# Two layers of a hybrid transformer: the token mixers of the latent blocks are moved into slots between the expert gathers

### Which function is being tuned?

```python
def token_mixers(p, attn_o, ..., w_out):
    zg = p[..., QKV_WIDTH:QKV_WIDTH + 2 * GMLP_WIDTH]
    zc = p[..., QKV_WIDTH + 2 * GMLP_WIDTH:]
    y_g = chunk_gmlp(zg, gmlp_ln_g, gmlp_ln_b, gmlp_w_s, gmlp_b_s)
    y_c = conformer_conv(zc, conv_w_dw, conv_b_dw, conv_ln_g, conv_ln_b, conv_w_pw, conv_b_pw)
    return jnp.concatenate([attn_o, y_g, y_c], axis=-1) @ w_out

# peer_ffn, for a block xb of 128 tokens
        q = (xb @ w_q).reshape(T, PEER_HEADS, 2, PEER_QDIM // 2)
        s = jnp.einsum('thpd,hpkd->thpk', q, sub_keys, preferred_element_type=jnp.float32)
        s_top, i_top = lax.top_k(s, PEER_TOPK)
        ...
        act = jax.nn.gelu(jnp.einsum('thkd,td->thk', u_tab[experts], xb))
        w = (gate * act).astype(xb.dtype)
        return jnp.einsum('thk,thkd->td', w, v_tab[experts])

# each layer
        p_lat = modulate(x_lat, sh1, sc1) @ w_in[l]
        p_ctx = modulate(x_ctx, csh1, csc1) @ w_in[l]
        k_c, v_c = attn_keys_values(p_ctx, k_norm_g[l])          # context reads context alone
        ...
        o_lat = blocked_attention(q_l, k_all, v_all)             # latents read latents and context
        y_lat = token_mixers(p_lat, o_lat, *mix_params)
        x_lat_new = layer_norm(ALPHA * x_lat + g1 * y_lat, ln1_g[l], ln1_b[l])
        f_lat = peer_ffn(modulate(x_lat_new, sh2, sc2), peer_w_q[l], peer_sub_keys[l], peer_u[l], peer_v[l])
        x_lat_new = layer_norm(ALPHA * x_lat_new + g2 * f_lat, ln2_g[l], ln2_b[l])
```

### Which lines change?

The phases are gone: every part of a layer is a stage that a list places ahead of the gathers (FRONT) or beside them (BESIDE). New kinds are I (projection, norms, rotation, gating and spatial MLP of the named blocks), T (taps), C (the rest of the convolution), L and K (small weights, sub keys); two stages in one tuple advance together, and ("W", l, (g,)) waits until head g. Ahead of layer 0's gathers stand only the context blocks' stages and the modulation; the latent blocks' projection, taps, convolution and all of their attention run in slots. Layer 1's projection of the context and of the first three latent blocks runs beside layer 0's gathers, so that the fourth block's projection, one block's attention, the taps and the convolution of all four and the output projection of one are left between the layers. Before, the output projection and the queries of two blocks were grouped there.

A head has 8 slots instead of 4, each beside 2 pairs of rows. Stage I projects 256 columns at a time; a full I loads 7 chunks of 1 MB and runs for blocks 4-5 and 0-3 of layer 0 and for blocks 0-1, 2 and 3 of layer 1 (blocks 4-5 there take one chunk). The two query chunks are each loaded as four copies with runs of 256 bytes. Layer 1 has three F stages and three G stages of 4 and 8 chunks, before two of each. Chunks of layer 0's front go through a ring of four buffers, all others through a ring of two.

```diff
-QUARTER = TOPK // 4
+EIGHTH = TOPK // 8
...
-FIRST_D = [list(range(NLAT, NB)) + [0], [0, 1]]
-FIRST_F = [[0, 1], [0, 1]]
-STAGES = [[("G", [0, 1]), ("D", [1, 2, 3]), ("F", [2]), ("G", [2]), ("F", [3, 4, 5]), ("G", [3, 4, 5]), ("M", [])],
-          [("G", [0, 1]), ("D", [2, 3]), ("F", [2, 3]), ("G", [2, 3])]]
...
+FRONT = [[("M", 0, (0, MFIRST)), ("L", 0, ()), ("I", 0, (4, 5)), (("D", 0, (4, 5)), ("M", 0, (MFIRST, BMC)), ("T", 0, (4, 5))),
+          ("C", 0, (4, 5)), ("K", 0, ()), ("F", 0, (0, 1))],
+         [("I", 1, (3,)), (("D", 1, (0,)), ("T", 1, (0, 1, 2, 3))), ("C", 1, (0, 1, 2, 3)), ("K", 1, ()), ("F", 1, (0,))]]
+BESIDE = [[("G", 0, (0, 1)), ("I", 0, (0, 1, 2, 3)), (("D", 0, (0,)), ("T", 0, (0, 1, 2, 3))), ("C", 0, (0, 1, 2, 3)), ("F", 0, (2,)), ("G", 0, (2,)),
+           ("D", 0, (1, 2, 3)), ("W", 0, (18,)), ("F", 0, (3, 4, 5)), ("G", 0, (3, 4, 5)), ("M", 1, (0, BMC)), ("L", 1, ()), ("I", 1, (4, 5)),
+           ("W", 0, (37,)), ("I", 1, (0, 1)), ("W", 0, (45,)), ("I", 1, (2,))],
+          [("G", 1, (0,)), ("D", 1, (1,)), ("F", 1, (1,)), ("G", 1, (1,)), ("D", 1, (2, 3)), ("F", 1, (2, 3)), ("G", 1, (2, 3))]]
...
+    def plan(self):
+
+        n = self.n
+        at = {k: c * n for c, k in enumerate(self.kinds)}
+        items = []
+        for k, f in at.items():
+            for j in range(n):
+                if k in ("kv", "q0", "q1"):
+                    items.append((6 + f + j, 0, k, j))
+                if k == "gv":
+                    items.append((7 + f + j, 1, "gm", j))
+                    items.append((9 + f + j, 2, "yt", j))
+                if k == "g":
+                    items.append((6 + f + j, 3, "gt", j))
+        self.first = at
+        self.items = sorted(items)
+        self.slots = max(x[0] for x in self.items) + 2
...
+        place_of, uses = {}, {}
+        for s in every:
+            for c in range(s.chunks()):
+                pre = s.front and s.layer == 0
+                kind = "pre" if pre else "w2"
+                nth = uses.get(kind, 0)
+                uses[kind] = nth + 1
+                slot = nth % (WP if pre else 2)
+                loads = 16
+                if s.kind == "M" and s.layer:
+                    loads = 32
+                if s.kind == "I" and s.kinds[c][0] == "q":
+                    loads = 64
+                value = uses.get((kind, slot), 0) + loads
+                uses[(kind, slot)] = value
+                place_of[(s.chunk, c)] = (kind, nth, slot, value)
...
+        def staged(parts, table, clock):
+
+            for part in parts:
+                group = [table[s.kind](s) for s in (part if isinstance(part, tuple) else (part,)) if s.kind != "W"]
+                if not isinstance(part, tuple) and part.kind == "W":
+                    while clock[0] < part.members[0]:
+                        yield
+                while group:
+                    left = []
+                    for slot in group:
+                        if next(slot, "end") != "end":
+                            left.append(slot)
+                    group = left
+                    if group:
+                        yield
...
+                if s.kind == "I":
+                    w = a["w_in"][s.layer]
+                    k = s.kinds[c]
+                    if k[0] == "q":
+                        for j in range(2):
+                            for g in range(NKV):
+                                h = g * REP + 2 * int(k[1]) + j
+                                part = slice((j * NKV + g) * HD, (j * NKV + g + 1) * HD)
+                                sp.dma_start(dst[:, :, part], w[:, h * HD:(h + 1) * HD].rearrange("(k p) n -> p k n", p=P)).then_inc(ready, 16)
+                        return
+                    at = {"kv": AW, "u": QKV, "gv": QKV + GW, "a": QKV + 2 * GW, "g": QKV + 2 * GW + CW}[k]
+                    sp.dma_start(dst, w[:, at:at + BW].rearrange("(k p) n -> p k n", p=P)).then_inc(ready, 16)
+                    return
+                src = (a["w_out"] if s.kind == "F" else a["peer_w_q"])[s.layer]
...
+            def projected(s):
+                n = s.n
+                psum_free(s)
+
+                def piece(f):
+                    c, j = divmod(f, n)
+                    w = weights(s, c)
+                    pe.wait_ge(*S.of(s, "i_he", j + 1))
+                    if f >= 4:
+                        pe.wait_ge(*S.of(s, "i_ev", f - 3))
                     for k in range(KD):
-                        mm = pe.matmul(PS[0:2, i % 2, :], cond[:, :, k], w[:, k, :], start=(k == 0), stop=(k == KD - 1))
-                    mm.then_inc(S["mod_mm"], 1)
...
+            def taps(s):
+                n = s.n * P
+                ctx_stream = s.members[0] >= NLAT
+                t0 = 0 if ctx_stream else s.members[0] * P
+                earlier(dve, s, "i_mm", "i_ta", "lw_ev", "ph_h", "c_pw")
+                done = [0, 0]
+                todo = [(tap, c) for tap in range(TAPS) for c in range(2)]
+                share = -(-len(todo) // TAP_SLOTS)
+                for i in range(TAP_SLOTS):
+                    for tap, c in todo[i * share:(i + 1) * share]:
+                        src, acc = cin[:, c, t0 + tap:t0 + tap + n], cacc[:, c, 0:n]
+                        at = GROUPS + c * (TAPS + 2)
+                        wcol = cols[:, at + tap:at + tap + 1]
+                        if tap == 0:
+                            ins = dve.tensor_scalar(acc, src, wcol, cols[:, at + TAPS:at + TAPS + 1], ALU.mult, ALU.add)
+                        else:
+                            ch.need(done[c])
+                            ins = dve.scalar_tensor_tensor(acc, src, wcol, acc, ALU.mult, ALU.add)
+                        if (tap, c) == todo[-1]:
+                            ins.then_inc(S["t_end"], 1)
+                        else:
+                            done[c] = ch.post(ins)
+                    yield
...
-                extra = beside()
+                    dve.tensor_tensor(X[:, t, :], X[:, t, :], lrows[:, 3, :], ALU.add).then_inc(S["ep"], 1)
+                    dve.wait_ge(*S.at(layer, "ep", p + 1))
+
+                extra = staged(beside[layer], table, clock)
                 for _ in range(PRE[layer]):
                     next(extra, None)
                 for g in range(AHEAD):
                     best_experts(g)
                 for g in range(heads + LAG):
+                    clock[0] = g
                     ended = (g - LAG) // PH - 1
-                    for quarter in range(4):
+                    for eighth in range(8):
                         if g < heads:
-                            products(g, quarter * QUARTER)
-                        if quarter == 1 and ended >= 0 and g % PH == LAG:
+                            products(g, eighth * EIGHTH)
+                        if eighth == 2 and ended >= 0 and g % PH == LAG:
                             leave(ended)
-                        if quarter == 1 and ended >= 0 and g % PH == LAG + 1:
+                        if eighth == 2 and ended >= 0 and g % PH == LAG + 1:
                             settle(ended)
-                        if quarter == 2 and 1 <= g <= heads:
+                        if eighth == 5 and 1 <= g <= heads:
                             weigh(g - 1)
-                        if quarter == 3 and g + AHEAD < heads:
+                        if eighth == 7 and g + AHEAD < heads:
                             best_experts(g + AHEAD)
                         next(extra, None)
                 for _ in extra:
...
```

More of the change, by code:

```diff
@@ L108, in in_owner, with settled_at, mixed_slots @@
[L108 to L115, removed]
 def keys_of(t):
     return range(NB) if t < NLAT else range(NLAT, NB)
+def settled_at(s, j):
+    return 3 * s.n + 2 + 2 * j
+def mixed_slots(s):
+    return settled_at(s, s.n - 1) + 4
 class Stage:
-    def __init__(self, kind, members, units, pieces, halves, places, chunk):
-        self.kind, self.members = kind, members
-        self.units, self.pieces, self.halves, self.places, self.chunk = units, pieces, halves, places, chunk
-    def chunks(self):
-        return {"D": 0, "F": OUTC, "G": QC, "M": BMC}[self.kind]
@@ L133, in stages_of @@
[L133 to L149, removed]
@@ new lines, in program, with one, part @@
+def program():
+    base, every, chunks = {}, [], 0
+    def one(spec, front):
+        nonlocal chunks
+        s = Stage(*spec, front, dict(base))
+        s.chunk = chunks
+        chunks += s.chunks()
+        for name, count in s.gives.items():
+            base[name] = base.get(name, 0) + count
+        every.append(s)
+        return s
+    def part(specs, front):
+        return [tuple(one(x, front) for x in spec) if isinstance(spec[0], tuple) else one(spec, front) for spec in specs]
+    front, beside = [], []
+    for layer in range(DEPTH):
+        front.append(part(FRONT[layer], True))
+        beside.append(part(BESIDE[layer], False))
+    return every, front, beside, base
@@ L182, in __init__ @@
         self.sems = sems
```

(135 more changed lines are left out.)

1649 lines of the change are left out of this document (796 added, 853 removed).

### Where does the old version spend its time?

One profiled execution on the slowest core, in us unless ns is written; L12 is line 12 of the kernel. 1 busy time (PEld: TensorE's weight loads), 2 busy tenths in 40 slices (PEclk: granted clock), 3 DMA queues, 4 the chain that ended last, 5 costly groups with the idle time before them and its releaser, 6 DMA issues.

```text
span 4889.9 us, 34374 instructions
## 1 busy us (share of the span) xinstructions
PE 3068.5 (63%) x10642; PEld 1220.5 (25%) x10642; DVE 2912.0 (60%) x6807; ACT 698.1 (14%) x1502; POOL 2890.1 (59%) x2609
## 2 busy tenths in 40 slices
PE   7987646656757766555555557865666675555555
PEld 1445423323412211111101013544223231011111
DVE  1264786657777865456556513549756886665651
ACT  0133013311111001001001001420221110110100
POOL 0000267767676777677777750004777777777774
PEclk9976879978878878766677779978788896777678
DMA  7211589999999999999999993127999999999997
GB/s 251 63 35 36 193 313 354 350 355 383 388 362 353 379 375 392 381 369 369 365 355 372 366 347 78 37 69 259 344 346 395 368 397 363 360 377 366 356 377 284
DMA packets 485396, 1501.32 MB, mean 307 GB/s; under 512 B 43966, under 2 KB 138232, under 8 KB 485206
## 3 DMA queue, kind: packets, MB, share of 16 engines
q0 software_dynamic: 372480, 1354.79, 74.3%
q1 hardware_dynamic: 112736, 144.34, 8.7%
HBM read 1496.76 MB, written 2.20 MB: 307 GB/s over the span
## 4 chain that ended last, share of the span: by engine, by line
POOL 32%; PE 21%; issue 18%; DMA 17%; DVE 7%; another core or an unknown queue 2%; ACT 2%; SPq 0%; POOLq 0%; ACTq 0%; DVEq 0%
POOL arena L504 17%; POOL arena L490 15%; DMA arena<-in_peer_v_dram,turned_i 11%; PE PS L1098 6%; PE PS L831 5%; DVE arena L1482 2%; DMA arena<-in_peer_u_dram,lists 2%; PE PS L947 2%; PE PS L980 2%; DMA arena<-in_b_mod_dram 2%; PE PS L902 1%; PE PS L923 1%; DMA arena<-in_w_mod_dram 1%; PE PS L814 1%
## 5 line engine op out<-in xcount | busy, mean ns | idle before, releaser
L1098 PE MATMUL PS<-arena,spread 128*32 128x512 f32 x5120 | 1662.3, 800 | 1354.2 <-DMA arena<-in_peer_v_dram,turned_i 1250.9
L1482 DVE CUSTOM_DVE_ANT_0 arena<-arena,H2V 128x1024 f32<-128x1024 f32 x1280 | 1538.2, 1223 | 1198.8 <-DMA arena<-in_peer_u_dram,lists 1149.0
L490 POOL DMA_INDIRECT arena<-in_peer_u_dram,lists x1280 | 1427.0, 1115 | 908.0 <-DVE lists L1468 459.6
L504 POOL DMA_INDIRECT arena<-in_peer_v_dram,turned_i x1280 | 1434.4, 1121 | 617.4 <-issue 344.6
L1098 PEld LDWEIGHTS PS<-arena,spread 128*32 128x32 f32 x5120 | 338.6, 130 | 2541.1 <-issue 2520.9
L529 ACT ACTIVATE arena<-PS 128x256 f32<-128x256 f32 (+4 forms) x228 | 120.2, 530 | 1084.8 <-PE PS L980 319.6
L980 PE MATMUL PS<-hTl,arena 128*128 128x256 f32 (+2 forms) x1024 | 246.7, 398 | 1.4 <-ACTq L312 1.4
L831 PE MATMUL PS<-arena,hTl 128*128 128x448 f32 x512 | 200.8, 552 | 12.0 <-ACT hTl L529 8.2
L980 PEld LDWEIGHTS PS<-hTl,arena 128*128 128x128 f32 x1024 | 183.0, 202 | 51.8 <-issue 5.1
L472 POOL DMA_DIRECT2D arena<-in_gmlp_w_s_dram x2 | 1.6, 786 | 318.7 <-ACTq L312 318.7
L529 ACT ACTIVATE spread<-turned_w 32x16 f32<-32x16 f32 x320 | 72.1, 225 | 807.3 <-DVE turned_w L1498 502.1
(11 more groups left out here) (185 smaller groups left out, 2859.2 us busy)
## 6 DMA issues: line engine op xcount, KB each, us to landing
arena<-in_peer_w_q_dram SPq DMA_DIRECT2D x40, 1024.0 KB
arena<-in_w_mod_dram SPq DMA_DIRECT2D x12, 2048.0 KB, 8.8
arena<-in_w_mod_dram SPq DMA_DIRECT2D x24, 1024.0 KB
arena<-in_w_out_dram SPq DMA_DIRECT2D x20, 1024.0 KB
arena<-in_peer_u_dram,lists POOLq DMA_INDIRECT x1280
arena<-in_peer_v_dram,turned_i POOLq DMA_INDIRECT x1280
arena<-in_w_in_dram SPq DMA_DIRECT2D x8, 1792.0 KB, 7.8
arena<-modd SPq DMA_DIRECT2D x15, 512.0 KB, 7.2
```

What stands on the lines that cost most here:

```text
L490: pool.indirect_dma_start(uring[:, k % UR, :], None, a["peer_u"], bass.IndirectOffsetOnAxis(ap=idx[:, column:column + 1], axis=0)).then_in ...
L504: pool.indirect_dma_start(vring[:, slot, :], None, a["peer_v"], bass.IndirectOffsetOnAxis(ap=turned_i[:, pair % TKS, i:i + 1], axis=0)).th ...
L1098: mm = pe.matmul(PS[WIN * c:WIN * (c + 1), j, :], spread[:, i * WIN:(i + 1) * WIN], vring[:, slot, j * 512:(j + 1) * 512], start=(pair % P ...
L1482: dve.tensor_tensor_reduce(uring[:, k % UR, :], uring[:, k % UR, :], x, 1.0, 0.0, ALU.mult, ALU.add, actv[:, col:col + 1]).then_inc(S["g_u ...
```

### What were the times without the change?

| | us |
|---|---|
| median of 3 runs | 4887.16 (4871.95 to 4899.3) |
| profiled execution, its own time | 4891.77 |
| its span in the trace | 4889.9 |
| busy: PE / DVE / POOL / ACT | 3068.5 / 2912.0 / 2890.1 / 698.1 |
| moved by DMA | 1501.32 MB, 307 GB/s over the span |
| of that by the gathers' queue | 1354.79 MB |

### What did the forecast say?

The prediction took the kernel as bound by DMA with gathers and by chains between PE, DVE and ACT without. Its terms, -231 + 95 + 79 = -57 us, gave 4830 us, 8 in 10 between 4700 and 4980.

### What happened to the run time?

Change in run time: -2.9%.

The changed kernel takes 4743.9 us (median of 8 runs, 4727.55 to 4751.1), the kernel before 4882.77 us beside it: a ratio of 0.9708, 95% interval 0.9689 to 0.9727, so about 143 us or 2.9% less (the medians differ by 139 us). The forecast was 4830 us. The profiled execution took 4725.39 us.

A forecast was written before the change was run, and what follows sets the result against it.

The forecast's parts named there:

- Direction and mechanism: Gathers are bound by DMA, stretches without them by PE, DVE and ACT chains; moving work beside gathers is faster, chance 0.60.
- the size of the stretches without gathers: Before layer 0's gathers and between the layers: first gather near 415 us (-143), turn 287 us (-88), -231 in the sum.
- the chains left for one or two blocks: In the two stretches without gathers: chains that stay for one or two blocks have little to hide their waits.
- 95 us for bytes: Beside the gathers: projection weights read again, 23 MB in layer 0 and 13 MB in layer 1, cost 61 + 34 us.
- 79 us for dense slots: Beside the gathers: slots with attention or top keys exceed two pairs' some 6 us, the rings run dry, +79 us.
- The price of layer 1's second loads: Beside layer 1's gathers: 13 MB more of projection weights are loaded at about 380 GB/s, costing 34 us.
- The prediction's way to a slower kernel: Denser slots cost 250 us instead of 79 and short chains gain only 170: about 5060 us; chance of slower 0.26.
- short chains: In the stretches without gathers: in the slower case their shortening gains only 170 us.

### Why was the prediction wrong: the short stretches were costed too long?

**The cause of the gain.** Layer 0's latent blocks (their projection, taps, convolution and first attention block) no longer run while DMA has nothing to do. With these stages alone put back ahead of the gathers, the kernel took 0.9995 (0.9978 to 1.0011) of the time before, against 0.9708 for the whole change: that part is worth 140 us. The first gather then started at 527.4 us instead of 330.9 us, and 45 to 76 us of the 196.5 came back as shorter gathers. Layer 1's projection of three latent blocks, put back behind layer 0's last head, cost another 53 us. With both put back the kernel took 1.0112 (1.0057 to 1.0166) of the time before, 197 us more than the changed kernel against 140 + 53: within the noise the two add up and carry the gain, and what else was rearranged costs about 1% on balance.

**Direction and mechanism were right.** The prediction said that the gathers are bound by DMA, that the stretches without them are bound by chains of PE, DVE and ACT, and that moving work from the second to the first pays. DMA is at 0.95 to 0.97 in the gathers of both kernels and at 0.22 to 0.48 outside. Outside, PE is the fullest engine, busy for 64 to 78% of the time.

**The step that failed is the size of the stretches without gathers.** The prediction sized the first gather at 415 us and the stretch between the layers at 287 us, together 231 us less than before. They became 331 and 225.5 us, together 385 less. It feared that the chains left for one or two blocks would have little to hide their waits, and gave no working stage by stage. PE is busy for 390 us of the two stretches that are left, so the 702 us of the forecast would have held 312 us of idle PE, against 223 before; it was 166. The work that moved was also more than the forecast's 231 us: the latent stages of layer 0, put back ahead of the gathers, alone delay the first one by 196.5 us, and layer 1's projection of three blocks, put back, lengthens the stretch between the layers by 98 us. The remaining 31 us of the first stretch come from its rearrangement, and 57 us of the second from the smaller groups of layer 1.

Windows over the stages of the changed kernel's first stretch, in order: context projection; context attention with taps and the rest of the modulation; convolution; output projection and norms; first queries.

```profile
79.00:134.00 55.00, 54.04 (x261) 46.96 (x259) 12.07 (x40) 21.93 (x84) 0.00 (x0) 0.98 0.39 124
134.00:221.00 87.00, 81.42 (x366) 33.42 (x365) 39.59 (x125) 23.83 (x73) 0.00 (x0) 0.96 0.57 189
221.00:243.00 22.00, 11.66 (x54) 7.70 (x52) 4.46 (x14) 11.15 (x25) 0.00 (x0) 0.69 0.54 166
243.00:298.00 55.00, 31.82 (x145) 27.42 (x145) 26.47 (x44) 4.70 (x10) 0.00 (x0) 0.80 0.11 40
298.00:331.00 33.00, 30.08 (x131) 24.46 (x132) 20.56 (x88) 3.90 (x9) 0.15 (x1) 0.92 0.27 83
```

The projection of two blocks keeps PE busy for 54 of 55 us. Its steps (slots, which every engine takes in the same order) interleave one chunk's matmuls with the last chunk's norms and transposes, so even a short chain ran at PE's pace, eight matmuls of 379 ns, or 3.0 us a piece. The attention stretch is 81 of 87 us PE, since the modulation's remaining 16 chunks fill the gaps that the attention leaves. Before, the modulation took its own 120 us, and the attention of three blocks some 125 us behind the projection. PE idles to any extent only in the convolution (busy 12 of 22 us) and in the output projection with its norms (32 of 55 us). So the projections and the merged attention cost little more than PE's busy time, 2.6 to 3.3 us a slot (21 slots of the context projection in about 55 us; 59 slots of the stages put back in 197 us); the output projection does pay for waits.

The trace before had the rows for this. The projection of all six blocks, then the output projection of two blocks with its norms, then their first queries:

```profile
120.00:295.00 175.00, 158.18 (x452) 82.79 (x453) 52.44 (x80) 24.08 (x53) 4.16 (x6) 0.96 0.20 45
...
471.00:526.00 55.00, 31.83 (x144) 27.38 (x144) 26.47 (x44) 5.26 (x11) 0.00 (x0) 0.79 0.36 117
526.00:558.00 32.00, 29.04 (x129) 23.66 (x130) 20.07 (x86) 3.90 (x9) 0.00 (x0) 0.93 0.24 77
```

A third of the projection's 158 us is 53 us for two blocks, and 55 were measured. The other two stages took 55 and 32 us before and 55 and 33 us after: their waits did not grow.

**The terms under the gathers.** The prediction had 95 us for bytes and 79 us for dense slots, 174 in all; the gathers grew by 218 us in the profiled executions. The bytes were right, 36.4 MB in all for a forecast of 36, and so was their price. With 20.2 MB of the moved projections' weights not loaded (the kernel then computes something else), the time fell by 49 us, and the stretch by 56: 2.4 to 2.8 us a MB, against the 2.6 that 380 GB/s gives. The Trainium skill, "DMA: Bandwidth & Descriptors", section "Issuing engines are not separate DMA queues", states that transfers started by any engine run on the same 16 DMA engines and interleave. By that, weights loaded while these engines are full delay the gathers by what they weigh, and this run agrees. With the bytes at 95 us, 123 us of the 218 are left for dense slots and the rest of the rearrangement, where the forecast had 79: this term was too small. Three runs bear on it. With both moves undone, the gathers still took 167 us more than before, of which bytes explain some 48. With layer 1 grouped by two blocks as before, its gathers took 1590 us against 1543, 46 us more at nearly the same bytes (350 GB/s over 1590 us, 361 over 1543, both 557 MB). And with the same bytes as in the changed kernel, and layer 1's modulation and projections in every second slot, the time fell by 42 us. In layer 0's early slots their share is the rest of the 45 to 76 us that the latent stages took from the gathers, of which their 7.3 MB account for 18 to 20 us. That part was not isolated by a run of its own, as those stages have a deadline ahead of head 14 and can't be spread. The price of layer 1's second loads was about right as well, 34 us for 13 MB: grouped by two again, the stretch between the layers was 57 us longer, the gathers of layer 1 some 30 us shorter, and the whole 27 us slower.

**The prediction's way to a slower kernel did not come.** It needed dense slots to cost 250 us and short chains to gain 170. All that came back in the gathers, bytes included, was 218 us.

### What carries over to other kernels?

Where a stretch leaves the limiting resource idle and another is full of it, work for any other resource belongs in the second, even if it must load its weights again: 197 us of PE-bound stages without gathers cost 45 to 76 us beside them, bytes included. Cost a software-pipelined chain first by the busy time of its fullest engine, from that engine's own rows, and add a wait only where the same stage shows it in the trace before (here the output projection, with PE busy for 32 of 55 us). And spread the moved work as thinly as its deadlines allow: here a step in every second slot instead of every slot, for layer 1's stages alone, was worth another 42 us at the same bytes.

### What did the runs show of the hardware?

The clock of TensorE was another in the same work. In the kernel before, in the attention of the context blocks at 320 to 380 us, the granted clock was 0.50, the 1.2 GHz level; in the changed kernel, with the modulation's matmuls between the attention's, it was 0.90 to 1.00 from 140 to 220 us, next to the 2.4 GHz level. Two windows, of the kernel before and then of the changed one:

```profile
320.00:340.00 20.00, 16.20 (x46) 8.29 (x44) 19.61 (x50) 8.78 (x28) 0.00 (x0) 0.50 0.00 1
```

```profile
140.00:160.00 20.00, 20.00 (x92) 8.14 (x91) 11.88 (x38) 5.47 (x17) 0.00 (x0) 1.00 0.63 211
```

The score matmul of the same shape (64 partitions, 256 columns) took 705 ns there and 427 ns here in the mean, over 120 to 430 us of each:

```profile
L902 PE MATMUL PS<-kT,H2V 64*128 64x256 f32 x32 | 19.1, 705 | 4.0 <-ACT arena L612 3.5 <-ACTq L312 0.5
```

```profile
L1112 PE MATMUL PS<-kT,H2V 64*128 64x256 f32 x32 | 11.1, 427 | 0.7 <-ACT cin L665 0.7
```

The Trainium skill, "TensorE: Matmul & The Clock Gate", Part 1, states that the gate follows how busy PE has been. These windows fit it (PE busy for all of 20 us at 1.00, for 16 of 20 us at 0.50), but no run here changed PE's load alone. A window of the kernel before, right behind its attention, has the full clock with PE busy for only 12.8 of 20 us, so the busy time of a window alone does not tell its level:

```profile
400.00:420.00 20.00, 12.83 (x92) 10.04 (x92) 5.80 (x13) 10.85 (x21) 0.00 (x0) 1.00 0.04 15
```

That work merged into a sparse chain speeds up that chain is thus suggested, not shown. It was not a cause of much of this result: the gain vanished with the latent stages ahead although the context attention still ran merged with the modulation. The whole rearrangement of the first stretch, of which the clock is a part, was worth 31 us there.
